# A fused decoder layer on one core: the MoE sums opened from the turned activations, and the freed rows used for half a weight tile

**Trace summary.** How to read it: one execution, slowest core, us unless ns; L and a number is a source line. 1 busy time by engine, 2 the same in 40 slices (tenths; PEclk the granted TensorE clock), 3 DMA queues, 4 the chain that set the end, 5 groups by cost and what they waited for, 6 DMA issues and landing times.

```text
span 987.7 us, 15502 instructions
## 1 busy us (share of the span) xinstructions
PE 972.6 (98%) x6366; PEld 700.5 (71%) x6367; DVE 516.1 (52%) x1051; ACT 392.1 (40%) x707; POOL 53.4 (5%) x54
## 2 busy tenths in 40 slices
PE   9999999999999999999999999999999999999995
PEld 8999999999999999999984444444444444444342
DVE  6988555767679976765675433223222232222124
ACT  6776435656577743555341122112211221122113
POOL 0000102324200000000000000000000000000000
PEclk9999999999999999999999999999999999999998
DMA  8584534333354554656969999999999999999993
GB/s 315 187 307 174 197 139 140 124 125 126 129 176 166 186 198 172 241 211 255 405 253 362 415 420 419 420 420 420 419 420 420 419 420 420 420 420 420 421 419 122
DMA packets 42982, 292.43 MB, mean 296 GB/s; under 512 B 4760, under 2 KB 6944, under 8 KB 8352
## 3 DMA queue, kind: packets, MB, share of 16 engines
q1 hardware_dynamic: 42128, 286.19, 73.3%
q0 software_dynamic: 784, 5.24, 1.4%
HBM read 290.36 MB, written 2.63 MB: 297 GB/s over the span
## 4 chain that ended last, share of the span: by engine, by line
PE 89%; SPq 5%; DMA 3%; DVE 2%; issue 0%; ACT 0%; DVEq 0%; ACTq 0%
PE stream L1631 33%; PE stream L1988 19%; PE stream L2012 10%; PE stream L1656 9%; PE work L1977 5%; SPq L532 5%; DMA place_w<-in_wstream 3%; PE stream L1998 1%; PE stream L1929 1%; PE work L1755 1%; PE stream L1937 1%; PE stream L1931 1%; PE stream L1935 1%; PE work L1731 1%; PE work L1862 1%; PE work L1844 1%
## 5 line engine op out<-in xcount | busy, mean ns | idle before, releaser
L1032 DVE TENSOR_TENSOR w_lo<-raw,w_hi 128x1024 fp32r<-128x1024 f32 x142 | 172.4, 1233 | 54.0 <-ACT w_hi L699 53.7
L1988 PE MATMUL stream<-ring,xg 128*64 128x512 f32 x640 | 197.3, 593 | 1.7 <-DMA ring<-in_wstream 1.0
L699 ACT ACTIVATE w_hi<-raw 128x1024 fp32r<-128x1024 f32 x142 | 147.3, 1052 | 58.4 <-DMA raw<-in_wdense 41.5
L1631 PE MATMUL stream<-xT_hi,w_hi 128*128 128x256 f32 x560 | 159.4, 285 | 0.0
L1631 PE MATMUL stream<-xT_lo,w_hi 128*128 128x256 f32 x560 | 157.9, 282 | 0.0
L1631 PE MATMUL stream<-xT_hi,w_lo 128*128 128x256 f32 x560 | 157.8, 282 | 0.0
L1988 PEld LDWEIGHTS stream<-ring,xg 128*64 128x64 f32 x640 | 62.6, 137 | 92.2 <-issue 92.2
L1631 PEld LDWEIGHTS stream<-xT_hi,w_hi 128*128 128x128 f32 x560 | 106.1, 190 | 3.7 <-issue 3.1
L1631 PEld LDWEIGHTS stream<-xT_hi,w_lo 128*128 128x128 f32 x560 | 105.9, 189 | 0.0
L1631 PEld LDWEIGHTS stream<-xT_lo,w_hi 128*128 128x128 f32 x560 | 105.6, 189 | 0.0
L1502 DVE TENSOR_TENSOR hh<-h,stream 128x256 f32<-128x256 f32 x32 | 13.5, 421 | 173.3 <-ACT h L961 173.3
(11 more groups left out here) (389 smaller groups left out, 2019.4 us busy)
## 6 DMA issues: line engine op xcount, KB each, us to landing
ring<-in_wstream SPq DMA_DIRECT2D x120, 1024.0 KB, 19.4
raw<-in_wdense SPq DMA_DIRECT2D x72, 1024.0 KB, 4.8
place_e<-in_wstream SPq DMA_DIRECT2D x24, 1024.0 KB, 19.1
place_m<-in_wstream SPq DMA_DIRECT2D x12, 1024.0 KB, 17.6
place_c<-in_wstream SPq DMA_DIRECT2D x12, 1024.0 KB, 19.5
place_w<-in_wstream SPq DMA_DIRECT2D x12, 1024.0 KB, 19.1
place_x<-in_wstream SPq DMA_DIRECT2D x12, 1024.0 KB, 21.2
ln<-in_lnp POOLq DMA_DIRECT2D x3, 1024.0 KB, 7.0
```

The lines of the kernel that those rows point to most:

```text
L699: nc.scalar.activation(w_hi[:, q % ROUNDED, :], raw[:, q % 6, :], ACT.Copy).then_inc(w_rounded, 1)
L1032: tt(w_lo[:, q % 6, :], raw[:, q % 6, :], w_hi[:, q % ROUNDED, :].bitcast(F32), ALU.subtract).then_inc(w_rest, 1)
L1631: last = mm(S[n % 4][:, 0:SEQ], w[:, b, :], a[:, kb, :], start=(kb + j == 0), stop=(kb == chunks * KB - 1 and j == len(parts) - 1))
L1988: last = mm(S[2][e * SLOTS:(e + 1) * SLOTS, :], feature_block(buf, kb)[:, col + e * SLOTS:col + (e + 1) * SLOTS], tiles[e][kb // 4][:, kb ...
```

**Timings so far.**

| | us |
|---|---|
| median of 3 runs | 989.04 (988.66 to 990.14) |
| the profiled execution's own time | 989.82 |
| its span | 987.7 |
| PE busy | 972.6 (98%) |
| DVE busy | 516.1 (52%) |
| ACT busy | 392.1 (40%) |
| down product of pair 0 (from the chain of waits) | 526.79 to 530.37 |
| gate and up of the last pair start | 960.68 |

**Computes.**

```python
x = layer_norm(DN_ALPHA * x + memory_cross_attention(...), ln2_g, ln2_b)       # x2
x = layer_norm(DN_ALPHA * x + moe_ffn(x, ...), ln3_g, ln3_b)

# moe_ffn: t (256 x 1024), EXPERT_FF = SHARED_FF = 256, ROUTED_SCALE = 2.5
y = (jax.nn.silu(gu[:, :SHARED_FF]) * gu[:, SHARED_FF:]) @ w_sh_down           # gu = t @ w_sh_gu
for e in range(N_EXPERTS):
    gu = t @ w_exp_gu[e]
    h = jax.nn.silu(gu[:, :EXPERT_FF]) * gu[:, EXPERT_FF:]
    y = y + gates[:, e:e + 1] * (h @ w_exp_down[e])
```

**Change tried.** The four banks are opened by turning the columns of x2T back with plain fp32 products against the identity, so they hold x2 itself and VectorE's eight operations on them go. Since the banks then hold the sum divided by ALPHA, the gates and the shared expert's hidden rows are divided by ALPHA, and the epsilon of the third norm by its square. The 1 MB of ln2 is free from then on: it takes the first half of pair 0's first tile (`spare`), and the first half of place 0 gets the ninth tile's first half already before the expert stage. The first refill goes by quarters of 0.5 MB, released at a quarter, a half and three quarters of pair 0's gate and up product and at its end.

```diff
-        ln2 = sb("ln2", [P, 2, D], G)
+        spare = sb("spare", half_tile, G)
...
-        def expert_count(pair, kind):
-            return ((3 * pair + kind) // RING + 1) * 16
+        def expert_count(pair, kind, half):
+            n = 3 * pair + kind
+            uses = n // RING + 1
+            if n % RING == 0 and half == 0:
+                uses -= 1
+            elif n >= RING and n % RING < 2:
+                uses += 1
+            return uses * 16
...
             sp.wait_ge(proj_ready, out_index("ssd", KB - 1) + 1)
-            for x in range(3):
-                expert_halves(x, x)
+            expert_half(0, 0, 1)
+            expert_halves(1, 1)
+            expert_halves(2, 2)
...
             sp.wait_ge(proj_ready, out_index("cvb", 3) + 1)
+            sp.dma_start(spare[:], wstream[0][:, 0:TILE // 2]).then_inc(spare_ld, 16)
             expert_halves(4, 4)
...
             expert_half(6, 6, 1)
+            expert_half(0, RING, 0)
             sp.wait_ge(proj_ready, DONE[-1])
             expert_halves(7, 7)
+            def expert_quarter(place, x, quarter):
+                cols = slice(quarter * (TILE // 4), (quarter + 1) * (TILE // 4))
+                sp.dma_start(places[place][quarter // 2][:, quarter % 2 * (TILE // 4):(quarter % 2 + 1) * (TILE // 4)],
+                             wstream[x][:, cols]).then_inc(expert_ld[place][quarter // 2], 16)
+
+            def first_refill():
+                for quarter in range(4):
+                    if quarter < 3:
+                        sp.wait_ge(gu_half, quarter + 1)
+                    else:
+                        sp.wait_ge(gu_mm, 1)
+                    if quarter >= 2:
+                        expert_quarter(0, RING, quarter)
+                    expert_quarter(1, RING + 1, quarter)
+                sp.wait_ge(down_mm, 2)
+                expert_halves(2, RING + 2)
...
-                    sp.wait_ge((gu_half, gu_mm)[half], pair + 1)
+                    if half == 0:
+                        sp.wait_ge(gu_half, pair + 3)
+                    else:
+                        sp.wait_ge(gu_mm, pair + 1)
...
-            for pair in range(refilled):
+            first_refill()
+            for pair in range(1, refilled):
                 refill(pair, 3 * pair % RING, RING + 3 * pair)
...
-            pool.wait_ge(proj_ready, out_index("cvb", 3) + 1)
-            pool.dma_start(ln2[:], lnp[1:2].rearrange("a b d -> (a b) d").partition_broadcast(P)).then_inc(ln_ld, 16)
...
-                                     W[1 - t][:, 0:SEQ].rearrange("p (k q) -> p k q", k=2), ACT.Copy).then_inc(hsT_cp, 1)
+                                     W[1 - t][:, 0:SEQ].rearrange("p (k q) -> p k q", k=2), ACT.Copy,
+                                     scale=1.0 / ALPHA).then_inc(hsT_cp, 1)
...
-                link(ts(gates_e[:, t, :], gates_e[:, t, :], w_rcp[:, t:t + 1], ROUTED_SCALE, ALU.mult, ALU.mult))
+                link(ts(gates_e[:, t, :], gates_e[:, t, :], w_rcp[:, t:t + 1], ROUTED_SCALE / ALPHA, ALU.mult, ALU.mult))
...
-            def residual():
-
-                for n in range(4):
-                    ve.wait_ge(sums_open, n + 1)
-                    cols = slice(n % 2 * 512, (n % 2 + 1) * 512)
-                    ins = stt(W[n][:], W[n][:], ALPHA, ln2[:, 0, cols], ALU.mult, ALU.mult)
-                link(ins)
-                for n in range(4):
-                    cols = slice(n % 2 * 512, (n % 2 + 1) * 512)
-                    stt(W[n][:], ln2[:, 1, cols], ALPHA, W[n][:], ALU.mult, ALU.add).then_inc(residual_done, 1)
...
-                if pair == 0:
-                    ve.wait_ge(ln_ld, 32)
-                    residual()
...
                 for t in range(TB):
-                    for c in range(2):
-                        cols = slice(c * 512, (c + 1) * 512)
-                        mm(W[2 * t + c][:], turner[:, 0, 0:P], xn_hi[:, t, cols], start=True, stop=False,
-                           skip_group_check=True)
-                        mm(W[2 * t + c][:], turner[:, 0, 0:P], xn_lo[:, t, cols], start=False, stop=False,
-                           skip_group_check=True).then_inc(sums_open, 1)
+                    for k in range(KB):
+                        mm(W[2 * t + k // 4][:, k % 4 * P:(k % 4 + 1) * P], x2T[:, k, t * P:(t + 1) * P], ident,
+                           start=(k % 4 == 0), stop=False, skip_group_check=True)
...
-                    if kb == KB // 2 - 1:
+                    if kb in parts_end:
                         last.then_inc(gu_half, 1)
...
+                tiles = [places[expert_tile(pair, e)] for e in range(2)]
+                if pair == 0:
+                    tiles[0] = (spare[:], places[0][1])
+                gate_up(buf, col, tiles, gu_mm, landed, (1, 3, 5) if pair == 0 else (KB // 2 - 1,))
...
-                    if pair == 1:
-                        pe.wait_ge(residual_done, 4)
```

More of the change, by code:

```diff
@@ L403, in layer_kernel @@
         down_mm = sem("down_mm")
-        sums_open = sem("sums_open")
         moe_mm = sem("moe_mm")
@@ L489, in layer_kernel @@
         yl_done = sem("yl_done")
-        residual_done = sem("residual_done")
+        spare_ld = sem("spare_ld")
         item_done = sem("item_done")
@@ L1005, in _ @@
                                           accum_out=half_square[:, c:c + 1]))
-            step(nc.scalar.activation(half_square[:, 1:2], half_square[:, 1:2], ACT.Copy, scale=1.0 / D, bias=EPS))
+            step(nc.scalar.activation(half_square[:, 1:2], half_square[:, 1:2], ACT.Copy, scale=1.0 / D,
+                                      bias=EPS / ALPHA ** 2))
             nc.scalar.activation(half_var[:, 0:1], half_square[:, 0:1], ACT.Sqrt, scale=1.0 / D,
@@ L1256, in _, with variance @@
                 chunk_rests(n)
-            def variance(t, pieces):
+            def variance(t, pieces, eps=EPS):
                 link(nc.vector.bn_aggr(mv[:, t, :], bn[:, t, 0:pieces].rearrange("p c s -> p (c s)")))
                 ts(neg_mean[:, t:t + 1], mv[:, t, 0:1], -1.0, None, ALU.mult)
-                link(ts(rvar[:, t:t + 1], mv[:, t, 1:2], EPS, None, ALU.add))
+                link(ts(rvar[:, t:t + 1], mv[:, t, 1:2], eps, None, ALU.add))
                 nc.vector.reciprocal(rvar[:, t:t + 1], rvar[:, t:t + 1]).then_inc(ln_var, 1)
@@ L1566, in _ @@
             link(ins)
-            variance(0, 2)
-            ve.wait_ge(ln_ld, 48)
+            variance(0, 2, EPS / ALPHA ** 2)
+            ve.wait_ge(ln_ld, 32)
             def subtract_third_mean(t):
@@ L1980, in scatter, with gate_up @@
                     last.then_inc(done, 1)
-            def gate_up(buf, col, tiles, done, landed=None):
+            def gate_up(buf, col, tiles, done, landed=None, parts_end=(KB // 2 - 1,)):
                 for kb in range(KB):
@@ L2024, in landed @@
                     for kind in range(2):
-                        pe.wait_ge(expert_ld[expert_tile(pair, kind)][half], expert_count(pair, kind))
-                gate_up(buf, col, [places[expert_tile(pair, e)] for e in range(2)], gu_mm, landed)
+                        if (pair, kind, half) == (0, 0, 0):
+                            pe.wait_ge(spare_ld, 16)
+                        else:
+                            pe.wait_ge(expert_ld[expert_tile(pair, kind)][half], expert_count(pair, kind, half))
+                tiles = [places[expert_tile(pair, e)] for e in range(2)]
+                if pair == 0:
+                    tiles[0] = (spare[:], places[0][1])
+                gate_up(buf, col, tiles, gu_mm, landed, (1, 3, 5) if pair == 0 else (KB // 2 - 1,))
                 if pair <= LAST_GROUP:
@@ L2057, in _ @@
                 for half in range(2):
-                    pe.wait_ge(expert_ld[expert_tile(pair, 2)][half], expert_count(pair, 2))
+                    pe.wait_ge(expert_ld[expert_tile(pair, 2)][half], expert_count(pair, 2, half))
                 down(0, places[expert_tile(pair, 2)], down_mm)
```

**Forecast.** It took two almost level streams, TensorE and the weight transfers at about 420 GB/s, to bound the expert stage. The longer opening shifts both by 1.6 us, giving 990.6 us, range 988.7 to 991.9, best case about 988.2.

**After the run.** Change in run time: +0.5%.

The changed kernel takes 994.11 us (median, 992.04 to 995.11) against 988.85 us of the kernel before in the same runs: 5.3 us more, ratio 1.005, 95% interval 1.0037 to 1.0063. The profiled execution takes 994.81 us and its span is 992.6 us, 4.9 us more than before.

The account below looks back on a forecast made before the run.

Parts of the forecast that it names:

- the spare half tile puts 1 MB (2.5 us at 420 GB/s) into an idle stretch: Weight transfers: the spare's megabyte goes out in idle time, only lengthening the gap before the tile awaiting pair 0's down product.
- The opening: TensorE, pair 0: opening the sums by turning x2 back takes 3.5 us instead of 1.87, adding 1.6 us without idle time.
- one way to a clear loss: Fp32 products at 0.125 us per instruction or more, or quarter transfers delaying the restart: 991.7 us; chance of slower 0.37.
- the weights sent earlier win next to nothing: Weight stream: the next tile still waits for pair 0's down product, so the earlier megabyte only lengthens the gap before it.
- forecast were some 5: Weight transfers: the gap before the tile that waits for pair 0's down product grows from some 0.7 to some 5 us.
- TensorE did not wait for the eight VectorE operations: Pair 0's opening: the eight removed VectorE operations were not waited for, since pair 1 does not stop for them.

**Why the prediction was wrong.**

The prediction put the time at 990.6 us, between 988.7 and 991.9, most likely without a clear change; measured were 994.1 us against 988.85.

- **The main cause, which it did not see: the spare half tile's 1 MB stands in the SyncE queue ahead of the shared expert's weights.** The spare half tile is the first half of pair 0's first weight tile, put where the second norm's rows had been. The shared expert's weights had landed 0.2 us before TensorE used them; now they take 15.7 us from issue to landing instead of 13.3. TensorE waits 2.8 us, the granted clock goes from 1.00 to 0.50 (from 2.4 to 1.2 GHz), and the twelve instructions behind the wait take 4.51 instead of 2.83 us. With nothing changed but the spare issued behind those weights, the kernel took 989.77 us against 989.29 before: 4.8 of the 5.3 us are gone.
- **The step that failed** is "the spare half tile puts 1 MB (2.5 us at 420 GB/s) into an idle stretch". That holds for the other megabyte that is sent early, the first half of the ninth tile (issued at about 505 us in the changed kernel, where the transfers move 4 GB/s). The spare does the opposite. Before, its weights were the first of six halves issued from 456.54 us on, which kept the transfers at 406 GB/s up to 474 us. Without them this stretch falls idle (90 GB/s from 472 to 474 us), and the spare goes out at 474.87 us, at the head of a stretch that moves over 400 GB/s from 476 to 502 us and in which TensorE needs the shared expert's weights next. The queue carries no more megabytes than before; one of them moved behind a pause. That the room for it is free from about 430 us on, when its former transfer went out on GpSimd's queue, did not help: a condition says when a transfer may start, and the order of its queue says when it does. The trace of before had all that was needed: the issues of SyncE between 456 and 480 us, and the landing of the shared expert's tile.
- **The clock was not priced.** The prediction counted waits as waits. With TensorE kept busy by twelve extra products during the same wait, the weights as late as ever, the kernel took 992.87 us; so 1.7 of the 5.3 us are the half clock after the wait and not the wait. The Trainium skill, "TensorE: Matmul & The Clock Gate", Part 1, says that "the default state is throttled, and activity releases the throttle"; this trace agrees, with 0.50 granted behind the idle 2.8 us and 1.00 where products filled it.
- **The opening was right.** Turning x2 back by plain fp32 products was forecast at 3.5 instead of 1.87 us, so 1.6 more; the trace has 3.57, so 1.70 more (0.112 us per instruction, below the 0.125 us that it named as one way to a clear loss), and between two kernels that differ only in the opening the time differs by 1.5 us (989.77 and 988.29).
- **That the weights sent earlier win next to nothing was right.** The eleventh tile, the first one that has to wait for pair 0's down product, still does so, and the transfers run dry ahead of it, longer than before (some 3.6 us of transfer time at 420 GB/s from 532 to 538 us, against 0.7 before; forecast were some 5). The kernel with the new opening and all transfers as before took 990.27 us; the one with the spare behind the shared expert's weights, the ninth tile's early half and the first refill by quarters took 989.77 us, with overlapping intervals, and in the traces 0.45 us of this half microsecond are there before pair 0 begins. Some 2 us of waits for weights at the end stayed in each of them.
- **That TensorE did not wait for the eight VectorE operations was right.** In the kernel before, the view of TensorE's waits from 480 us on has no wait for VectorE. The kernel that lacks these operations, with the new opening and the transfers of before, is 1.0 us slower than the kernel before, where the opening alone would make it 1.5 to 1.7 us; but it begins pair 0 already 0.7 us earlier, ahead of the place where these operations stood, so no gain from their going shows.
- **What adds up:** in all the kernels tried the difference to the kernel before is, within 0.3 us, the shift of pair 0's start (516.09 us before) and the 1.70 us of the longer opening where it is in; what comes behind pair 0 gave or took nothing beyond that.

| us, each against the kernel before | shift of pair 0's start | opening | sum | measured |
|---|---|---|---|---|
| the change | 3.70 | 1.70 | 5.4 | 5.3 |
| the change, TensorE kept busy during the wait | 1.62 | 1.70 | 3.3 | 3.6 |
| the change, the spare behind the shared expert's weights | -1.16 | 1.70 | 0.5 | 0.5 |
| the new opening, the transfers of before | -0.71 | 1.70 | 1.0 | 1.0 |
| the spare behind, the opening of before | -1.01 | 0 | -1.0 | -1.0 |

The spare's place in the queue is the difference of the first and the third row, 4.86 us in the traces and 4.8 in the runs: 1.7 for the clock and 3.1 for the late weights (the twelve instructions behind them begin at 495.00 us in the changed kernel and at 491.83 us with the spare behind). Why the last three begin pair 0 some 1 us earlier than the kernel before stays open. 0.50 to 0.78 us of it are there before cross-attention's output product, and the lack of the megabyte at 430 us may be the reason; it was not tried alone.

**What to carry to other kernels.**

A transfer that takes over the room of another does not take over its time: look up when its queue comes to it, what the batch that it is taken from leaves idle, what stands behind it in its new place, and how much earlier than needed that lands; with 0.2 us of slack, one megabyte moved within its queue cost 4.8 us. A prefetch helps only as far as the next transfer that has to wait for the computation; here that was the eleventh tile, and what was sent before it lengthened the gap. And price a wait of TensorE with the clock behind it: 2.8 us of waiting cost 1.7 us more in the products that followed.

**What was not expected of the hardware.**

After one wait of 2.8 us, with dense products ahead of it and behind it, the granted clock stood at 0.50 from 496 to 498 us and was back at 1.00 from 500 us on. The time of the changed kernel spread from 992.04 to 995.11 us over six runs, where the same late weights with TensorE kept busy gave 992.72 to 993.65 us over five; that the clock makes this difference was not shown.
